# Encoder block on eight cores: the tail between output projection and FFN reordered by token half, and three loads moved

### Which function is being tuned?

```python
def block_layer(x, ...):
    h = rmsnorm(x, norm_mix_pre)
    z = h @ w_in                       # D_MODEL = 1024
    aq, ak, av, mq, mk, mv, mo, gate_pre, ga, gm = jnp.split(z, idx, axis=-1)
    a_out = axial_gqa(aq, ak, av, q_norm, k_norm) @ w_attn_o
    m_out = bidir_mlstm(mq, mk, mv, mo, gate_pre, b_if, mlstm_norm) @ w_mlstm_o
    merged = jax.nn.sigmoid(ga) * a_out + jax.nn.sigmoid(gm) * m_out
    x = x + rmsnorm(merged @ w_out, norm_mix_post)
    h = rmsnorm(x, norm_ffn_pre)
    u = h @ w_up
    gate, val = u[..., :D_FF], u[..., D_FF:]          # D_FF = 2816
    gate = dwconv_centred(gate, conv_w, conv_b)       # width 3, along tokens
    y = (jax.nn.gelu(gate, approximate=True) * val) @ w_down
    return x + rmsnorm(y, norm_ffn_post)
```

### What does the change do?

- The output projection does features 0 to 3 for both token halves as they come (OUT_BOTH = 4); features 4 and 5 are then done for token half 0 alone, followed by 6 and 7 for half 0, and features 4 to 7 for half 1 come last.
- The norm chain of half 0 runs through to h2 before the chain of half 1 (beyond its squares) begins, on ScalarE and on VectorE. h2 of half 1 is transposed into PSUM banks 0 and 1 instead of 6 and 7.
- The first FFN tile is computed by token half: gate and value of half 0, the transpositions of half 1, gate and value of half 1. This doubles the number of its matmuls and halves their columns.
- The chunks gate 0, value 0, gate 1, value 1 get slots of their own (in the regions x, kq and h) and no longer wait for ring slots, only for the last gm tile. The rounding and splitting of gate 1 and value 1 stands ahead of the norm chain on both engines, where it stood behind it.
- x_own and norm_mix_post are loaded during the last head of the mLSTM stage, norm_ffn_pre at its end.

```diff
@@ -64,6 +64,14 @@
 OUT_EARLY = 6
+OUT_BOTH = 4
+EARLY = [("gate", 0), ("val", 0), ("gate", 1), ("val", 1)]
 MQ_EARLY = 2
 CHUNKS = [("tok", i) for i in range(3)] + [("aq", i) for i in range(4)]
@@ -320,6 +328,8 @@
     tail_gain = kq.take("tail_gain", [P, 3, D])
     x_own, x1 = kq.take("x_own", [P, 2, D]), kq.take("x1", [P, 2, D])
     part_m, part_sum = (kq.take(n, [P, 2, OWN]) for n in ("part_m", "part_sum"))
+    early_x = region("x").take("w_early_x", [P, 2, 2, D], F32R)
+    early_kq = kq.take("w_early_kq", [P, 2, D], F32R)
     gr = region("gates")
     ones = gr.take("ones", [P, P])
@@ -352,6 +362,7 @@
     conv, gelu = hr.take("ff_conv", [P, 3, OWN]), hr.take("ff_gelu", [P, 2, OWN])
     ff = hr.take("ff_act", [P, 2, OWN])
     ff_hi, ff_lo = (hr.take(f"ff_{s}", [P, 3, OWN], F32R) for s in ("hi", "lo"))
+    early_h = hr.take("w_early_h", [P, 2, D], F32R)
     def own(t):
         return slice(t * QT, (t + 1) * QT)
@@ -446,11 +457,18 @@
                 return {"gm": gm_done, "gate": gated, "val": valued, "down": down_done}[kind], i + 1
             return w_used, 1 + [x for x in CHUNKS if counted(x)].index((kind, i))
+        def part_of(c, part):
+            if CHUNKS[c] in EARLY:
+                i = EARLY.index(CHUNKS[c])
+                return early_x[:, i, part, :] if i < 2 else (early_kq, early_h)[i - 2][:, part, :]
+            return (w_hi, w_lo)[part][:, c % RING, :]
         def hi_of(kind, i):
-            return w_hi[:, CHUNK[kind, i] % RING, :]
+            return part_of(CHUNK[kind, i], 0)
         def lo_of(kind, i):
-            return w_lo[:, CHUNK[kind, i] % RING, :]
+            return part_of(CHUNK[kind, i], 1)
         def job_bank(j):
@@ -486,6 +504,10 @@
         def scores_bank(n):
             return 0 if n % 2 else 2
+        def h2_bank(t, half):
+            return half if t else 4 + half
         def both_halves(bank):
@@ -634,6 +656,9 @@
                 pool.wait_ge(m_squared, 2 * n + 2)
                 power(m_ss[0:QT, n, :], m_ms[0:QT, n, :], m_rs[0:QT, n, :], MD, m_rooted)
+            def load_gain(i, name, done):
+                pool.dma_start(tail_gain[0:QT, i, :], small[name].partition_broadcast(QT)).then_inc(done, 16)
             for n in range(MH):
                 after(pool, decayed, n)
@@ -641,6 +666,11 @@
                     pool.tensor_tensor(neg_tri[:, :, d, :], tri[:, :, d, :],
                                        negA[:, d * MH + n:d * MH + n + 1, :].to_broadcast([P, 2, OWN]),
                                        ALU.add).then_inc(logs_made, 1)
+                if n == MH - 1:
+                    pool.wait_ge(summed, 2 * NFAR)
+                    pool.dma_start(x_own[0:QT, :, :], x_rows.rearrange("(t p) d -> p t d", p=QT)).then_inc(tail_in, 16)
+                    load_gain(0, "norm_mix_post", tail_in)
                 after(pool, m_weighed, n)
                 for d in range(2):
@@ -657,14 +687,6 @@
             pool.wait_ge(m_weighed, MH)
-            def load_gain(i, name, done):
-                pool.dma_start(tail_gain[0:QT, i, :], small[name].partition_broadcast(QT)).then_inc(done, 16)
-            pool.wait_ge(branches, 3)
-            load_gain(0, "norm_mix_post", tail_in)
-            pool.wait_ge(branches, 4)
-            pool.dma_start(x_own[0:QT, :, :], x_rows.rearrange("(t p) d -> p t d", p=QT)).then_inc(tail_in, 16)
-            pool.wait_ge(branches, 5)
             load_gain(1, "norm_ffn_pre", tail_in)
             for i in range(6):
@@ -681,9 +703,12 @@
                 if c >= NCHUNK:
                     return
                 act.wait_ge(raw_in[c % RAW], 16 * (c // RAW + 1))
-                if c >= RING:
-                    act.wait_ge(*used_up(c - RING))
-                act.activation(w_hi[:, c % RING, 0:width(c)], raw[:, c % RAW, 0:width(c)], ACT.Copy).then_inc(w_hi_done, 1)
+                if CHUNKS[c] in EARLY:
+                    act.wait_ge(gm_done, KD)
+                elif c >= RING:
+                    act.wait_ge(*used_up(c - RING if CHUNKS[c - RING] not in EARLY else c - 2 * RING))
+                act.activation(part_of(c, 0)[:, 0:width(c)], raw[:, c % RAW, 0:width(c)], ACT.Copy).then_inc(w_hi_done, 1)
             def keep_hi(kt, mine, done):
@@ -1052,32 +1077,32 @@
                                accum_out=t_ss[0:QT, i, half:half + 1]).then_inc(p_squared, 1)
             def mix_squares(t, half):
-                product_squares(t, 2 * t + half, out_done, 2 * t + half + 1)
+                product_squares(2 * t, 2 * t + half, out_done, 2 * t + half + 1)
             def x1_squares(t):
                 for half in range(2):
                     act.wait_ge(x1_done, 2 * t + half + 1)
                     after(act, x1_squared, 2 * t + half)
                     act.activation(squares[0:QT, 1, :], x1[0:QT, t, half * BANK:(half + 1) * BANK], ACT.Square, scale=D ** -0.5,
-                                   accum_out=t_ss[0:QT, 2 + t, half:half + 1]).then_inc(x1_squared, 1)
+                                   accum_out=t_ss[0:QT, 2 * t + 1, half:half + 1]).then_inc(x1_squared, 1)
             def keep_h2(t):
                 for half in range(2):
                     act.wait_ge(h2_turned, 2 * t + half + 1)
                     act.activation(h2_hi[:, 4 * half:4 * half + 4, own(t)],
-                                   ps[:, 4 + 2 * t + half, 0:4 * QT].rearrange("p (k q) -> p k q", q=QT),
+                                   ps[:, h2_bank(t, half), 0:4 * QT].rearrange("p (k q) -> p k q", q=QT),
                                    ACT.Copy).then_inc(h2_hi_done, 1)
+            for f in range(OUT_EARLY, KD):
+                high(CHUNK["out", f] + RING)
             mix_squares(0, 0)
             mix_squares(0, 1)
+            x1_squares(0)
             mix_squares(1, 0)
             mix_squares(1, 1)
-            x1_squares(0)
+            keep_h2(0)
             x1_squares(1)
-            keep_h2(0)
             keep_h2(1)
-            for f in range(OUT_EARLY, KD):
-                high(CHUNK["out", f] + RING)
             def keep_ff(f):
@@ -1116,7 +1141,7 @@
                     return
                 n = width(c)
                 dve.wait_ge(w_hi_done, c + 1)
-                dve.tensor_tensor(w_lo[:, c % RING, 0:n], raw[:, c % RAW, 0:n], w_hi[:, c % RING, 0:n].bitcast(F32),
+                dve.tensor_tensor(part_of(c, 1)[:, 0:n], raw[:, c % RAW, 0:n], part_of(c, 0)[:, 0:n].bitcast(F32),
                                   ALU.subtract).then_inc(w_split, 1)
             def keep_lo(kt, mine, done):
@@ -1621,42 +1646,42 @@
             def add_mix(t, half):
                 dve.wait_ge(t_gained, 2 * t + 2)
-                rooted(t, y_n[0:QT, t, :], x_own[0:QT, t, :], ALU.add, x1[0:QT, t, :], x1_done, (half,))
+                rooted(2 * t, y_n[0:QT, t, :], x_own[0:QT, t, :], ALU.add, x1[0:QT, t, :], x1_done, (half,))
             def x1_mean(t):
                 dve.wait_ge(x1_squared, 2 * t + 2)
-                mean(2 + t)
+                mean(2 * t + 1)
             def norm_again(t, half):
                 dve.wait_ge(x1_done, 2 * t + 2)
-                rooted(2 + t, x1[0:QT, t, :], tail_gain[0:QT, 1, :], ALU.mult, xs2[0:QT, t, :], xs2_done, (half,))
+                rooted(2 * t + 1, x1[0:QT, t, :], tail_gain[0:QT, 1, :], ALU.mult, xs2[0:QT, t, :], xs2_done, (half,))
             def keep_h2(t):
                 for half in range(2):
                     mine = slice(4 * half, 4 * half + 4)
                     dve.wait_ge(h2_hi_done, 2 * t + half + 1)
-                    dve.tensor_tensor(h2_lo[:, mine, own(t)], ps[:, 4 + 2 * t + half, 0:4 * QT].rearrange("p (k q) -> p k q", q=QT),
+                    dve.tensor_tensor(h2_lo[:, mine, own(t)], ps[:, h2_bank(t, half), 0:4 * QT].rearrange("p (k q) -> p k q", q=QT),
                                       h2_hi[:, mine, own(t)].bitcast(F32), ALU.subtract).then_inc(h2_split, 1)
+            for f in range(OUT_EARLY, KD):
+                lower(CHUNK["out", f] + RING)
             dve.wait_ge(tail_in, 48)
             gained(0, 0, 0, 0)
             gained(0, 0, 0, 1)
             add_mix(0, 0)
             add_mix(0, 1)
-            gained(1, 1, 0, 0)
-            gained(1, 1, 0, 1)
+            x1_mean(0)
+            gained(2, 1, 0, 0)
+            norm_again(0, 0)
+            norm_again(0, 1)
+            gained(2, 1, 0, 1)
+            keep_h2(0)
             add_mix(1, 0)
-            x1_mean(0)
             add_mix(1, 1)
-            norm_again(0, 0)
             x1_mean(1)
-            norm_again(0, 1)
             norm_again(1, 0)
             norm_again(1, 1)
-            keep_h2(0)
             keep_h2(1)
-            for f in range(OUT_EARLY, KD):
-                lower(CHUNK["out", f] + RING)
             def keep_ff(f):
@@ -2051,13 +2076,13 @@
                 if f + 3 < KD:
                     gate_m(f + 3)
                 if f >= 2:
-                    for t in range(2):
+                    for t in range(2 if f - 2 < OUT_BOTH else 1):
```

(39 more changed lines are left out.)

### What did one profiled run look like?

One profiled execution on the slowest core, in us unless ns is written; L12 is line 12 of the kernel. 1 busy time (PEld: TensorE's weight loads), 2 busy tenths in 40 slices (PEclk: granted clock), 3 DMA queues, 4 the chain that ended last, 5 costly groups with the idle time before them and its releaser, 6 DMA issues.

```text
span 540.7 us, 8444 instructions; the slowest of 8 cores (530.1 to 540.7 us)
## 1 busy us (share of the span) xinstructions
PE 497.8 (92%) x3138; PEld 446.2 (83%) x3138; DVE 390.2 (72%) x710; ACT 299.8 (55%) x542; POOL 52.2 (10%) x74
## 2 busy tenths in 40 slices
PE   3799778999999999999998987969999999999995
PEld 3797758899999888988897976749998889988893
DVE  3777996999952426656778856686877877788775
ACT  6747768766634325343645635556655555556552
POOL 0004310000242000312012110020000000000000
PEclk9899979999999999999989997987999999999999
DMA  6654143222150004000423497635666666677742
GB/s 173 211 194 137 60 139 111 79 78 77 52 173 1 1 0 157 2 0 1 155 79 118 128 244 220 220 117 160 204 204 205 212 209 215 200 205 215 212 143 64
DMA packets 22472, 72.69 MB, mean 134 GB/s; under 512 B 3759, under 2 KB 4023, under 8 KB 22432
## 3 DMA queue, kind: packets, MB, share of 16 engines
q1 hardware_dynamic: 21568, 69.17, 41.2%
q0 software_dynamic: 864, 2.99, 2.0%
HBM read 71.29 MB, written 0.86 MB: 133 GB/s over the span
## 4 chain that ended last, share of the span: by engine, by line
PE 77%; DVE 7%; DMA 7%; ACT 3%; issue 2%; POOL 1%; SPq 0%; DVEq 0%; POOLq 0%; ACTq 0%
PE ps L213 17%; PE ps L205 14%; PE ps L207 13%; PE ps L206 13%; PE ps L214 8%; DMA w_raw<-in_weights 4%; DMA x_in_t<-in_x_t 3%; PE ps L1900 3%; DVE w_lo L1119 2%; PE ps L1888 2%; PE ps L1879 2%; PE ps L1902 1%; PE ps L1880 1%; ACT w_hi L686 1%; PE ps L1989 1%
## 5 line engine op out<-in xcount | busy, mean ns | idle before, releaser
L1119 DVE TENSOR_TENSOR w_lo<-w_raw,w_hi 128x1024 fp32r<-128x1024 f32 (+3 forms) x125 | 147.3, 1181 | 58.6 <-ACT w_hi L686 57.9
L213 PE MATMUL ps<-h,w_hi 128*128 128x416 f32 x512 | 159.5, 372 | 4.2 <-issue 1.8
L686 ACT ACTIVATE w_hi<-w_raw 128x1024 fp32r<-128x1024 f32 (+3 forms) x125 | 127.4, 1022 | 42.0 <-DMA w_raw<-in_weights 27.0
L214 PE MATMUL ps<-h,w_lo 128*128 128x208 f32 x512 | 133.3, 260 | 0.0
L213 PEld LDWEIGHTS ps<-h,w_hi 128*128 128x128 f32 x512 | 97.5, 190 | 8.5 <-issue 5.1
L214 PEld LDWEIGHTS ps<-h,w_lo 128*128 128x128 f32 x512 | 99.1, 194 | 1.2
L205 PE MATMUL ps<-w_hi,h 128*128 128x512 f32 (+3 forms) x208 | 75.0, 361 | 11.4 <-DVE w_lo L1119 7.9
L207 PE MATMUL ps<-w_lo,h 128*128 128x512 f32 (+3 forms) x208 | 74.0, 356 | 0.0
L206 PE MATMUL ps<-w_hi,h 128*128 128x512 f32 (+3 forms) x208 | 73.9, 356 | 0.0
L205 PEld LDWEIGHTS ps<-w_hi,h 128*128 128x128 f32 (+1 forms) x208 | 41.2, 198 | 16.9 <-issue 9.0
L207 PEld LDWEIGHTS ps<-w_lo,h 128*128 128x128 f32 (+1 forms) x208 | 41.1, 198 | 5.4
(11 more groups left out here) (258 smaller groups left out, 981.8 us busy)
## 6 DMA issues: line engine op xcount, KB each, us to landing
w_raw<-in_weights SPq DMA_DIRECT2D x114, 512.0 KB, 4.5
x_in_t<-in_x_t SPq DMA_DIRECT2D x7, 512.0 KB, 6.3
w_raw<-in_weights SPq DMA_DIRECT2D x8, 256.0 KB, 3.7
negA<-negA_scratch POOLq DMA_DIRECT2D x1, 832.0 KB, 4.9
x_own<-in_x_rows POOLq DMA_DIRECT2D x1, 832.0 KB, 10.7
out_y<-y_n SPq DMA_DIRECT2D x4, 208.0 KB
w_raw<-in_weights SPq DMA_DIRECT2D x2, 408.0 KB, 8.9
x_in_t<-in_x_t SPq DMA_DIRECT2D x2, 256.0 KB, 4.9
```

The lines of the kernel that those rows point to most:

```text
L213: pe.matmul(out, w_hi, x, start=first, stop=False, skip_group_check=True)
L214: return pe.matmul(out[:, 0, :], w_lo, x[:, 0, :], start=False, stop=last, skip_group_check=True)
L686: act.activation(w_hi[:, c % RING, 0:width(c)], raw[:, c % RAW, 0:width(c)], ACT.Copy).then_inc(w_hi_done, 1)
L1119: dve.tensor_tensor(w_lo[:, c % RING, 0:n], raw[:, c % RAW, 0:n], w_hi[:, c % RING, 0:n].bitcast(F32), ALU.subtract).then_inc(w_split, 1)
```

### How long did it take before?

| what | value |
|---|---|
| time, median of 3 (lowest to highest) | 540.65 us (537.27 to 541.89) |
| the profiled execution: its time, span of its slowest core (core 0) | 542.87 us, 540.7 us |
| spans of cores 1 to 7 | 530.3, 530.1, 532.6, 532.7, 531.0, 533.1, 534.8 us |
| busy share: PE, PEld, DVE, ACT, POOL | 92%, 83%, 72%, 55%, 10% |
| load of a weight chunk (512 KB), median from issue to landing | 4.5 us |
| load of x_own (832 KB) / norm_mix_post and norm_ffn_pre (416 KB each) | 10.7 us / 7.1 and 7.4 us |

### What happened to the run time?

Run time went up by 1.0%.

The changed kernel takes 545.33 us (543.04 to 546.35), the kernel before 539.98 us in the same session: ratio 1.010, 95% interval 1.0067 to 1.0134. It is slower by 1.0%, where a gain of 0.7% was forecast. Times here are medians over all executions, while ratios leave out the few in which one half of the chip's cores ran at a lower granted clock than the other. The profiled execution took 543.39 us. Its cores have spans of 537.5 to 541.3 us; before, seven of the eight stood at 530.1 to 534.8 and core 0 alone at 540.7.

A forecast was written before the change was run, and what follows sets the result against it. TensorE, busy for 92% of the span, was taken to bound the kernel. From 540.65 us, 6 us gained in the merge stage and 2.5 us given back in the tail made 537.0 us, range 531.0 to 542.0.

The forecast's parts named there:

- Loads moved out of the merge stage: Merge stage, core 0, 310 to 330 us: moving 1.66 MB of loads away removes TensorE waits and some lost clock, gaining 6 us.
- The norm chain waits for converted weights: Tail, ScalarE: value chunk 1 is converted only near 357.3 us, before the first square (352.17 before), so the head start is spent.
- From half 1's rows to the end of the first tile: Tail, TensorE: half 1's rows near 371.5 us, its half tile 3 to 4.5 us more, ending near 375.5 against 373 before.
- The second chain behind the first: Tail: the second half's normalised rows follow some 6 us after the first half's, which are ready near 365.5 us.
- The strongest way to slower: Merge stage stays bound by weight loads, winning nothing; blocked chain and colder clock cost 5 us: about 546 us.

### Why was the prediction wrong?

The main cause of the measured slowdown is the first FFN tile computed by token half. Put by itself into the kernel that has only its loads moved, it made that kernel 1.5% slower (from a ratio of 0.988 to the kernel before to one of 1.003), which is 8 us. The rest of the new tail costs time too, and the halves' earlier start pays only part of it back: with all of the tail the ratio is 1.010.

A pair is here two matmuls on one piece of the weights, one on both parts of the rows and one on the first part alone: 416 and 208 columns wide (full) in a whole tile, 208 and 104 (narrow) in a tile by halves. The first square is the start of the norm chain on ScalarE.

- **Loads moved out of the merge stage: right.** The forecast was a gain of 6 us. With nothing but the loads moved the kernel took 535.0 us against 541.9, 1.2% or 6.3 us by the ratio. Between 310 and 330 us core 0's TensorE went from 14.6 to 20.0 us busy, and the granted clock of the second ten from 0.82 to 1.00.
- **The norm chain waits for converted weights: right in kind.** The forecast was that ScalarE, in program order, would stand still for value chunk 1 before it squares anything, and that the head start would be spent. In the changed kernel the first square started directly behind that conversion, which had waited 2.77 us for its chunk. With the conversions of gate chunk 1 and value chunk 1 put back behind the chain the kernel was 0.9% faster, 5 us, and over all profiled kernels the first square came 4.2 us earlier without them ahead. The positions of this forecast are those of core 0, which was a straggler in the profiled execution: its first square stood at 352.17, the mean of the eight cores at 345.0.
- **From half 1's rows to the end of the first tile: the step that failed.** The forecast had half 1's rows ready 14.2 us behind the first square, and on core 0 they were, after 14.6 us (358.65). It then gave half 1's part of the tile 3 to 4.5 us, and half 0's part nothing, as if it were over by then. Measured on core 0 it is 11.5 us from these rows to the start of the next tile at 370.12: TensorE was at half 0's products until 361.02 (2.4 us), the transpositions and what follows them took 2.3 us, and half 1's products 6.8.
- **Why a half is so dear.** A matmul with half the columns did not take half the time: at the granted clock of 0.50 (1.2 GHz) a narrow pair goes every 0.43 us, where a full one goes every 0.56, so each half takes 6.8 us. In the narrow tile one weight load follows the other every 0.213 us, and two of them are the time of a pair. And the clock did not rise. A whole tile started at 0.50 as well, but the clock rose to 1.00 some 5 us into it and the later pairs took 0.30 us. The 13.7 us of narrow pairs stayed at 0.50 to the last on all eight cores, and the clock rose only 2.5 to 5.2 us into the full-width tile behind them, which therefore had most of its gate part at the low clock too.
- **The sum checks.** 32 narrow pairs at 0.43 us are 13.7 us. The 16 full pairs took 9 x 0.56 + 7 x 0.30 = 7.1 us. Eight further full pairs at 0.56 instead of 0.30 are 2.1 us. Together 13.7 - 7.1 + 2.1 = 8.7 us, and the stretch from the first square to the second value tile grew by 8.7 us (24.9 to 33.6) when nothing but the halves was added. Of this 13.7 - 16 x 0.56 = 4.7 us would be there at an unchanged clock of 0.50, and 4.0 us are the clock.
- **The second chain behind the first: missed in part.** The forecast had half 1's rows 6 us behind half 0's but charged it only to the half tile. With the first tile whole and all else as changed, TensorE waits for those rows, and the stretch behind the first square was 28.3 us, 3.4 us more than in the old, interleaved order. So the costs do not add up one by one: the whole tile gave the changed kernel back only 0.6%, 3 us, less than the 8 us that the halves cost by themselves. The transpositions of half 1 also stood behind half 0's products in TensorE's program; moving them between gate and value of half 0 gained nothing that could be measured, so that was no cause.
- **All together.** The moved loads gave 1.2%, the new tail took 2.2% (1.010 against 0.988), some 12 us where the forecast had 2.5. In the profiled executions the first square is 2.5 us later than with the loads alone (343.3 against 340.8) and the stretch behind it 8.0 us longer (32.9 against 24.9). In that stretch the tile starts 10.2 us after the first square instead of some 13, which the pause of 2.3 us between the halves nearly uses up. The work behind it was 1.6 us shorter, so the mean span is 8.9 us longer. The times themselves differ by 10 us (545.3 and 535.0, of two sessions), the ratios by 12; where this remainder lies is open. The strongest way to slower was put at 546 us, close to the 545.3 measured, but by luck: it had the loads win nothing, and they won all that was forecast, while the blocked chain and the colder clock, rightly named there, cost more than twice the 5 us they were given.

The Trainium skill, page "TensorE: Matmul & The Clock Gate", section "What's actually happening", says that "the default state is throttled, and activity releases the throttle". The whole tiles agree with it: the clock rose within the tile. The narrow tile shows that an engine whose busy column is full (12.99 of 13 us) can still stay at the low level.

The Trainium skill, page "TensorE: Matmul & The Clock Gate", section "LDWEIGHTS (loading the stationary operand)", says that a weight load takes as long as it has columns, about P / 1.2 ns for P columns. An estimate by it is 107 ns for each of these loads, the same for a half tile as for a whole one. The trace agrees that they are the same, 333 ns in the narrow tile and 326 to 334 in the whole one at the clock of 0.50, but not on the size: one starts every 213 ns in the narrow tile, and in the whole tile's part at 1.00 they are recorded at 188 to 191 ns. The measurement decides.

What stays open: whether narrow matmuls also pull down a clock that is high. With TensorE kept busy ahead of the tile, one core began it at 1.00 and fell to 0.50 after 1.1 us, but transpositions and short waits stood just ahead. The best kernel measured has the moved loads without any of the new tail: 535.0 us.

### What carries over to other kernels?

Cutting a matmul's moving operand in two to start its first half sooner doubles the weight loads, and here it also kept TensorE at half its clock: price it by its weight loads and at the low clock, and count what follows it too, before crediting the earlier start. In an engine that works in program order, a conversion that waits for a transfer must not stand ahead of the latency chain, even if its slot is free. Loads that the tail needs belong in a stretch whose DMA share is low; three of them, moved without a change elsewhere from where the share was 0.9 in the kernel before to where it was 0.25 to 0.62, were worth 1.2%.

### What did the runs show of the hardware?

- 13 us of matmuls without a gap, 208 and 104 columns wide, did not raise the granted clock from 0.50; it rose 2.5 to 5.2 us into the full-width pairs behind them.
- The pace of a narrow pair is 0.43 us at 0.50 and 0.22 us at 1.00; of a full pair 0.56 and 0.30 us. Halving the columns saved 24% and 27%, not 50%. In the narrow tile at 0.50 a 128x128 weight load starts every 0.213 us.
- In the kernel with its loads alone moved, the granted clock of all eight cores was 0.81 for 8 to 15 us around or behind the end of the second FFN tile, and the work behind that tile took 164.0 to 165.1 us instead of 162.9 to 163.2.
- In the changed kernel the busy share of TensorE rose from 92% to 93% of the span while the kernel became slower: busy time at the low clock counts as much as at the high one.
